# Attention with plain float32 values, one copy of the turned block by two engines, bias rows with the mask laid out, and the halo softmax in the V stage

## The chip, the cores and the metric

The kernel runs on the 8 cores of one Trainium2 chip, as one launch without collectives; each core computes 128 of the 1024 positions and keeps all it needs of the earlier ones. The metric is the device time of the slowest core in microseconds, the median of three executions. The trace is one profiled execution. Engines are named as in its rows: PE is TensorE's matmuls, PEld its weight loads, DVE is VectorE, ACT ScalarE, POOL GpSimd, SP SyncE, which issues the transfers.

## The reference

The network is two layers of a streaming encoder. The change lies in layer 0, in the attention half of its mixer:

```python
def chunked_rel_attention(q, k, v, qn_g, kn_g, rel_bias):
    # each frame attends to its own chunk of 64 and the 8 previous ones (a band of 576 keys)
    q = rms_norm(q.reshape(B, nc, CHUNK, ATT_HEADS, HEAD_DIM), qn_g)
    k = rms_norm(k.reshape(B, S, ATT_HEADS, HEAD_DIM), kn_g)
    s = jnp.einsum('bcqhd,bckhd->bchqk', q, kb) * (HEAD_DIM ** -0.5)
    s = jnp.where(valid, s + rel_bias[:, band_rel_index()], -1e30)
    p = jax.nn.softmax(s, axis=-1)
    o = jnp.einsum('bchqk,bckhd->bcqhd', p, vb)
```

There are 8 heads of width 64. The mixer joins the attention with a convolution branch (GLU, causal depthwise convolution of 31 taps, LayerNorm, SiLU) and applies one output projection. A gated feed-forward network, a gMLP layer and a second feed-forward network follow.

## The kernel before

Everything is float32 in and out. Matmuls of layer 0 and of the first feed-forward network split each operand into a high part, rounded to float32r, and a low part, the rest; `three` (line 625) issues the three products high x high, high x low and low x high. `both` (lines 636, 637) takes two products, high and low values against a moving tile that holds the high and the low probabilities side by side. Weights come as tiles of 128 x 1024, two per transfer (`load`, line 394), are rounded by ScalarE (1091) and the rest is taken by VectorE or POOL (1400, 491).

The order of the work of each engine is written out by hand, and engines meet only through semaphores. On PE, after the GLU, key and query tiles, comes the V stage: 28 steps g (4 weight tiles x 7 token tiles, 12 matmuls each), between which the roots (750), the convolution's mean (758) and variance (766, after step 21) are slipped in. ScalarE then takes the layer norm's root (1101, 1103), copies V out of the banks (1180) and applies SiLU (1219); VectorE centres and scales (1508, 1513).

Then come the 16 attention units s. A unit is one head of a pair and one of two query tiles of 128: pair s // 4, head s // 2 % 2, and own = s % 2, with 640 keys each. PE's loop issues in step s the scores of s, the transposes of s - 2 and the values of s - 3, and after the last scores the convolution half of the output blocks (`out_conv`). For a unit:

- POOL adds the mask row block to the bias that SP has brought (573; 16 transfers of 320 KB by line 420 into 3 slots, each slot free once VectorE's maximum of the unit three earlier is done);
- PE makes the scores in PS[s % 2]; VectorE adds the bias, negates and takes the minimum (1527);
- ScalarE takes the exponential with the row sums (1234); VectorE takes the reciprocal (1544) and scales (1546);
- PE transposes five blocks of 128 keys into PS[2] (834); ScalarE copies all 640 columns as the high part (1242), then VectorE subtracts for the low part (1550);
- PE takes 10 products of 256 columns in `values` (636, 637); ScalarE copies one half of the result (1251), VectorE adds the other (1557), ScalarE rounds (1256), and POOL subtracts for two units at once (545).

The values' high and low parts vh and vl are made per pair by ScalarE (1228) and POOL (540). For the 2 halo positions ahead of the own tiles, POOL clears and fills two query tiles in the middle of the units (551 to 566) and adds their mask (557); PE scores them after unit 15, one softmax of 16 rows x 576 keys follows (1538, 1234, 1546), then `halo_turn` (868), and at the very end 20 small products of 4 columns, `halo_values` (878), ahead of `out_conv(3)`. ScalarE and VectorE split them (1287, 1578). The output projection's attention half waits for all of it.

Of the kernel before, what the change touches and what calls it, by code (L numbers as in the profile page):

```python
# [25 lines left out]
P = 128  # L26
# [108 lines left out]
V_LOW_AT = (2, 5, 9, 13)  # L135

V_HIGH_AT = (2, 7, 11)
# [4 lines left out]
def program(nc, xw, wstream, params, bias, bsp, wsp, hbias, hmask, kmask, live, out):  # L142
    with ExitStack() as ctx:
# [30 lines left out]
        negmax = place("negmax", [P, 3])  # L174
        rsum = place("rsum", [P, 3])
        rinv = place("rinv", [P, 3])
# [16 lines left out]
        r_end = r_m + 4 * 2 * BANDW  # L193
# [8 lines left out]
        vh = [at(f"vh{i}", (r_hb, r_h)[i], [P, VT, P], F32R) for i in range(2)]  # L202
        vl = [at(f"vl{i}", (r_hb, r_h)[i] + 3584, [P, VT, P], F32R) for i in range(2)]
        cvh = at("cvh", r_h + 7168, [P, CB, MIX], F32R)
        hpt = at("hpt", r_h + 11296, [P, 5, 2 * NH])
        prob = at("prob", r_h + 11616, [P, 3, BANDW])
        hbm = at("hbm", r_h + 19296, [P, HKEYS])
        atl = at("atl", r_h + 21600, [P, NPAIR, MIX], F32R)
        osum = at("osum", r_h + 25728, [P, 2, 2, P])
        pt = [at(f"pt{i}", r_hb + 7168 + 5120 * i, [P, BANDW // P, 2, P], F32R) for i in range(2)]  # L210
        ath = at("ath", r_hb + 17408, [P, NPAIR, MIX], F32R)
        hs = at("hs", r_hb + 21536, [P, HKEYS])
# [42 lines left out]
        hqh = at("hqh", r_a, [P, NPAIR, P], F32R)  # L255
        hql = at("hql", r_a + 4 * NPAIR * P, [P, NPAIR, P], F32R)
# [10 lines left out]
        maskr = at("maskr", r_m, [P, 2, BANDW])  # L267
# [22 lines left out]
        par_in, const, mask_in, live_in = sem("par_in"), sem("const"), sem("mask_in"), sem("live_in")  # L290
# [13 lines left out]
        hb_in, hm_in, bm_ready, hbm_ready = sem("hb_in"), sem("hm_in"), sem("bm_ready"), sem("hbm_ready")  # L304
        sc_done, sc_seen, sc_max, hs_add = sem("sc_done"), sem("sc_seen"), sem("sc_max"), sem("hs_add")
        exp_done, p_inv, p_norm = sem("exp_done"), sem("p_inv"), sem("p_norm")
        pt_done, pt_hi, pt_lo = sem("pt_done"), sem("pt_hi"), sem("pt_lo")
        v_hi, v_lo, pv_done, o_hi, o_lo = sem("v_hi"), sem("v_lo"), sem("pv_done"), sem("o_hi"), sem("o_lo")
        o_cross, o_sum = sem("o_cross"), sem("o_sum")
        h_copy, h_done, ho_hi, ho_lo = sem("h_copy"), sem("h_done"), sem("ho_hi"), sem("ho_lo")  # L310
# [33 lines left out]

        def score_cols(n):
            return PS[n % 2][:].rearrange("p (a n) -> p a n", a=2)
# [24 lines left out]

# [15 lines left out]
        def _(sp):  # L388
# [21 lines left out]
            sp.dma_start(maskr[:], kmask).then_inc(mask_in, 16)  # L410
# [22 lines left out]
            sp.dma_start(hbm[0:2 * NH, :], hbias).then_inc(hb_in, 16)  # L433
            sp.dma_start(hs[0:2 * NH, :], hmask).then_inc(hm_in, 16)
# [7 lines left out]
            sp.wait_ge(o_lo, 2 * NPAIR)  # L442
            sp.wait_ge(ho_lo, 1)
# [43 lines left out]
        def _(pool):  # L487
# [50 lines left out]
            def v_low(p):  # L538
                pool.wait_ge(v_hi, p + 1)
                pool.tensor_tensor(vl[p % 2][:], vf[:, :, p * P:(p + 1) * P], vh[p % 2][:].bitcast(F32), ALU.subtract).then_inc(v_lo, 1)  # L540

            def o_low(p, own):
                pool.wait_ge(o_hi, 4 * p + own + 3)
                c = slice(2 + own * P, 2 + (own + 1) * P)
                pool.tensor_tensor(atl[:, p, c], osum[:, p % 2, own, :], ath[:, p, c].bitcast(F32), ALU.subtract).then_inc(o_lo, 1)

            def halo_queries():

                pool.wait_ge(ln_var, 1)  # L550
                pool.memset(hqh[:].bitcast(F32), 0.0).then_inc(hq_zero, 1)
                pool.memset(hql[:].bitcast(F32), 0.0).then_inc(hq_zero, 1)
                pool.wait_ge(hb_in, 16)
                pool.wait_ge(hm_in, 16)
                pool.wait_ge(k_lo, 2 * NPAIR)
                pool.wait_ge(hq_zero, 2)
                pool.tensor_tensor(hbm[0:2 * NH, :], hbm[0:2 * NH, :], hs[0:2 * NH, :], ALU.add).then_inc(hbm_ready, 1)
                pool.wait_ge(hbm_ready, 1)
                for p in range(NPAIR):
                    for i in range(2):  # L560
                        r, c = slice(64 * i, 64 * i + 64), slice(4 * p + 2 * i, 4 * p + 2 * i + 2)
                        if p or i:
                            pool.wait_ge(hq_in, 4 * p + 2 * i)
                        pool.tensor_copy(hqh[r, p, c], qh[r, p, 0:2].bitcast(F32)).then_inc(hq_in, 1)
                        pool.wait_ge(hq_in, 4 * p + 2 * i + 1)
                        pool.tensor_copy(hql[r, p, c], ql[r, p, 0:2].bitcast(F32)).then_inc(hq_in, 1)
                pool.wait_ge(hq_in, 4 * NPAIR)

            pool.wait_ge(mask_in, 16)
            for s in range(4 * NPAIR + 7):  # L570
                if s < 4 * NPAIR:
                    pool.wait_ge(bias_in[s % 3], 16 * (s // 3) + 16)
                    pool.tensor_tensor(bm[:, s % 3, :], bm[:, s % 3, :], maskr[:, s % 2, :], ALU.add).then_inc(bm_ready, 1)  # L573
                if s in V_LOW_AT:
                    v_low(V_LOW_AT.index(s))
                if s == 6:
                    pool.wait_ge(bm_ready, 7)
                    pool.wait_ge(v_lo, 2)
                    halo_queries()
                if s >= 9 and (s - 9) % 4 < 2:  # L580
                    o_low((s - 9) // 4, (s - 9) % 4)
# [39 lines left out]
        def _(pe):  # L621
# [146 lines left out]

            for q in range(4):
                t = T_V + q  # L770
                pe.wait_ge(*low_ready(t))
                for i in range(VT):
# [40 lines left out]
            def halo_scores():  # L813

                pe.wait_ge(hq_in, 4 * NPAIR)
                pe.wait_ge(sc_max, 4 * NPAIR - 1)
                for half in range(2):
                    c = slice(half * (HKEYS // 2), (half + 1) * (HKEYS // 2))
                    for p in range(NPAIR):
                        mm = three(PS[0][:, half * HALF:half * HALF + HKEYS // 2], (hqh, hql), (kh[p], kl[p]),  # L820
                                   (ALLP, p), (ALLP, c), p == 0, p == NPAIR - 1)
                mm.then_inc(sc_done, 1)

            def turn(s):
                pe.wait_ge(p_norm, s + 1)
                if s:

                    pe.wait_ge(pt_lo, s)
                else:

                    pe.wait_ge(ln_cent, CB)
                    pe.wait_ge(ln_ln, 1)
                for b in range(BANDW // P):
                    mm = pe.transpose(PS[2][:, b * P:(b + 1) * P], prob[:, s % 3, b * P:(b + 1) * P], ident[:])
                mm.then_inc(pt_done, 1)

            def values(s):
# [3 lines left out]
                if s >= 2:  # L841

                    pe.wait_ge(o_sum, s - 1)
# [953 lines left out]
```

## Time and profile before

| | us |
|---|---|
| median of three runs | 697.02 (695.61 to 698.16) |
| the profiled execution | 698.45 |
| its slowest core's span (core 0) | 696.7 |
| the spans of the eight cores | 690.9 to 696.7 |
| PE busy on that core | 655.8 (94%) |
| DVE, ACT, POOL busy | 379.1, 306.6, 230.8 |

### The profile page before, as it was taken

The numbers are of one execution on the slowest core, as the hardware profiler recorded it, in microseconds if no ns is written. First come the engines' busy times: TensorE is split into PE (matmuls) and PEld (weight loads), VectorE is DVE, ScalarE is ACT, GpSimd is POOL, SyncE is SP. The second block draws the span as 40 slices with busy tenths as digits, with TensorE's granted clock in tenths as the row PEclk, the third lists the DMA queues.
The fourth block names the chain that finished last, engine by engine and source line by source line (L and its number), as shares of the span: only waits on it lengthen the run. The fifth ranks groups of instructions, "written<-read, shape, count | busy, mean of one in ns | idle before, by whom it ended". The sixth has DMA issues, their size and how long they took to land.

```text
span 696.7 us, 11595 instructions; the slowest of 8 cores (690.9 to 696.7 us)
## 1 busy us (share of the span) xinstructions
PE 655.8 (94%) x4669; PEld 596.8 (86%) x4669; DVE 379.1 (54%) x700; ACT 306.6 (44%) x513; POOL 230.8 (33%) x237
## 2 busy tenths in 40 slices
PE   3769968999988999999999999989999999999998
PEld 3769856879877999999999999988899998887885
DVE  3695999753589618675555555573533302232232
ACT  5756122444756427755555555568341114111111
POOL 1659993300497014464444442251200010000000
PEclk9999996999899979999999999999999999999999
DMA  8934112302232215465555559853467795788830
GB/s 265 267 143 130 54 60 98 122 1 80 70 92 90 62 61 199 165 242 183 182 182 182 182 182 299 306 182 121 182 243 234 291 288 214 299 281 325 289 135 30
DMA packets 21844, 122.13 MB, mean 175 GB/s; under 512 B 2304, under 2 KB 5632, under 8 KB 8608
## 3 DMA queue, kind: packets, MB, share of 16 engines
q1 hardware_dynamic: 21792, 121.40, 51.1%
q8 instruction: 37, 0.61, 0.3%
q14 instruction: 15, 0.12, 0.1%
HBM read 120.86 MB, written 0.52 MB: 174 GB/s over the span
## 4 chain that ended last, share of the span: by engine, by line
PE 76%; DVE 12%; POOL 4%; ACT 3%; issue 2%; DMA 2%; SPq 0%; DVEq 0%; POOLq 0%; ACTq 0%
PE ps L625 44%; PE ps L654 15%; PE ps L942 5%; DVE acc L1454 5%; PE ps L1073 4%; DVE wl L1400 2%; POOL bm L573 2%; DMA raw<-wstream 2%; PE ps L750 1%; PE ps L878 1%; PE ps L1044 1%; POOL ssum L522 1%; ACT wh L1091 1%; DVE hlA L1425 1%; DVE hhA L1423 1%
## 5 line engine op out<-in xcount | busy, mean ns | idle before, releaser
L1091 ACT ACTIVATE wh<-raw 128x1024 fp32r<-128x1024 f32 x110 | 115.3, 1053 | 26.2 <-PE ps L625 17.3
L625 PE MATMUL ps<-hx,wh 128*128 128x258 f32 (+1 forms) x704 | 126.7, 282 | 0.0
L1400 DVE TENSOR_TENSOR wl<-raw,wh 128x1024 fp32r<-128x1024 f32 x83 | 108.2, 1307 | 28.2 <-ACT wh L1091 28.1
L625 PEld LDWEIGHTS ps<-hx,wh 128*128 128x128 f32 x704 | 108.2, 189 | 0.1
L491 POOL TENSOR_TENSOR wl<-raw,wh 128x1024 fp32r<-128x1024 f32 x27 | 65.7, 2434 | 119.5 <-ACT wh L1091 119.5
L625 PE MATMUL ps<-hx,wl 128*128 128x258 f32 (+1 forms) x352 | 98.7, 280 | 0.0
L654 PEld LDWEIGHTS ps<-hf,ring 128*128 128x128 f32 x704 | 81.6, 191 | 6.8 <-issue 6.7
L654 PE MATMUL ps<-hf,ring 128*128 128x130 f32 (+1 forms) x704 | 82.3, 275 | 0.0
L1334 ACT ACTIVATE tC<-tG,par 128x256 f32<-128x256 f32 (+1 forms) x44 | 24.1, 547 | 115.3 <-DVE tG L1628 115.2
L1628 DVE TENSOR_TENSOR tG<-ps,rstdN 128x258 f32<-128x258 f32 (+1 forms) x44 | 15.8, 359 | 97.7 <-PE ps L654 56.6
L625 PEld LDWEIGHTS ps<-hx,wl 128*128 128x128 f32 x352 | 66.7, 189 | 0.0
L625 PE MATMUL ps<-hhB,wh 128*128 128x288 f32 (+2 forms) x128 | 42.8, 334 | 19.5 <-DVE hlB L1417 11.3
L625 PE MATMUL ps<-hidh,wh 128*128 128x256 f32 x176 | 48.8, 277 | 0.8 <-DVE hidl L1621 0.8
L1454 DVE SCALAR_TENSOR_TENSOR acc<-a,par,acc 128x258 f32<-128x258 f32 x90 | 49.4, 619 | 0.0
L625 PE MATMUL ps<-hidl,wh 128*128 128x256 f32 x176 | 48.7, 277 | 0.0
L625 PE MATMUL ps<-hidh,wl 128*128 128x256 f32 x176 | 48.6, 276 | 0.0
L625 PEld LDWEIGHTS ps<-hhB,wh 128*128 128x128 f32 x128 | 26.9, 210 | 24.5 <-issue 14.5
L573 POOL TENSOR_TENSOR bm<-bm,maskr 128x640 f32<-128x640 f32 x16 | 28.9, 1811 | 53.0 <-DMA bm<-bias 52.9
L590 POOL TENSOR_TENSOR ssum<-ssum,sq 128x258 f32<-128x258 f32 (+2 forms) x21 | 14.2, 674 | 92.2 <-ACT sq L1390 79.3
L625 PE MATMUL ps<-wh,hx 128*128 128x512 f32 x128 | 40.9, 397 | 1.0 <-DVE hx L1585 1.0
L625 PE MATMUL ps<-hlB,wh 128*128 128x288 f32 (+2 forms) x128 | 41.4, 323 | 0.0
L625 PE MATMUL ps<-hhB,wl 128*128 128x288 f32 (+2 forms) x128 | 41.2, 322 | 0.0
(229 smaller groups left out, 1475.5 us busy)
## 6 DMA issues: line engine op xcount, KB each, us to landing
raw<-wstream SPq DMA_DIRECT2D x68, 1024.0 KB, 6.0
ring<-wstream SPq DMA_DIRECT2D x28, 1024.0 KB, 8.2
ringd<-wstream SPq DMA_DIRECT2D x7, 1024.0 KB, 6.1
bm<-bias SPq DMA_DIRECT2D x16, 320.0 KB, 2.9
xold<-xw SPq DMA_DIRECT2D x2, 896.0 KB, 16.4
xnew<-xw SPq DMA_DIRECT2D x4, 384.0 KB, 9.4
x<-xw SPq DMA_DIRECT2D x8, 129.0 KB, 2.9
raw<-wstream SPq DMA_DIRECT2D x2, 512.0 KB, 8.1
```

The source lines that it names most:

```text
L491: pool.tensor_tensor(wl[:, t % NW, :], raw[:, t // 2 % ND, t % 2 * 1024:(t % 2 + 1) * 1024], wh[:, t % NW, :].bitcast(F32), ALU.subtract). ...
L573: pool.tensor_tensor(bm[:, s % 3, :], bm[:, s % 3, :], maskr[:, s % 2, :], ALU.add).then_inc(bm_ready, 1)
L590: pool.tensor_tensor(ssum[:, c0:c1], ssum[:, c0:c1], sq[:, m % 2, c0:c1], ALU.add).then_inc(n_sum, 1)
L625: mm = pe.matmul(out, a_, b_, start=first and i == 0, stop=last and i == 2)
L654: mm = pe.matmul(out, native(n)[:, half * 1024 + k * P:half * 1024 + (k + 1) * P], hf[:, k, c0:], start=k == 0, stop=k == KB - 1)
L942: mm = pe.matmul(bank(4 + i), hidf[:, b % 2, :], down_tiles(b // 2)[:, b % 2 * 1024 + i * HALF:b % 2 * 1024 + (i + 1) * HALF], start=False ...
L1073: mm = pe.matmul(bank(m % 2, 0, OWN + 2), native(8 + m)[:, b * P:(b + 1) * P], u[:, b, :], start=b == 0, stop=b == GB - 1)
L1091: act.activation(wh[:, t % NW, :], raw[:, t // 2 % ND, t % 2 * 1024:(t % 2 + 1) * 1024], ACT.Copy).then_inc(w_hi, 1)
L1334: act.activation(tC[:, b % 2, 0:up_n], tG[:, b % 2, 2:2 + up_n], ACT.Identity, scale=col(dw + 2), bias=col(dw + 3)).then_inc(g_tap2, 1)
L1400: dve.tensor_tensor(wl[:, t % NW, :], raw[:, t // 2 % ND, t % 2 * 1024:(t % 2 + 1) * 1024], wh[:, t % NW, :].bitcast(F32), ALU.subtract).t ...
L1454: dve.scalar_tensor_tensor(out=acc[:, m, :], in0=a[:, m, k:k + MIX], scalar=col(C_CONVW + m * TAPS + k), in1=acc[:, m, :], op0=ALU.mult, o ...
L1628: dve.tensor_tensor(G, bank(b % 2, 0, gate_n), rstdN[:, g0:MIX], ALU.mult).then_inc(g_out, 1)
```

## The change

- Values: vf in plain float32 is the stationary operand, pt in plain float32 the moving one. `both`, vh, vl, the low half of pt and the summing of the two halves of the result are gone. A unit has five products of 128 or 130 columns.
- The turned block goes to banks 4 (three blocks) and 5 (two). ScalarE copies the left 384 columns and VectorE the right 256, each as soon as the transposes are done. In VectorE's order the right copy of s - 2 stands ahead of the scaling of s - 1.
- The result's high part is one ScalarE copy, its low part one VectorE subtraction per unit, straight from the bank.
- Bias: the host lays out one masked block of 128 x 640 per unit and core. The mask transfer and POOL's adds are gone; VectorE's maximum waits for the transfer.
- Halo: its bias rows are loaded at the start, masked. Its query tiles are small (80 columns), filled by POOL with 4 copies before the units. `halo_scores` comes after step 20 of the V stage, with 16 stationary columns, its softmax on VectorE and ScalarE between the layer norm's parts, and `halo_turn` after step 25. Its values have no products of their own beyond a 2-column one over the first 64 keys in every unit of own = 0: the other keys' probabilities are put by POOL as two columns ahead of pt[0] (`halo_columns`), so that those products have 130 columns.

The diff, cut to this:

```diff
+HALO_AT, HALO_TURN_AT = 20, 25
+LEFT = 3
...
-            sp.dma_start(maskr[:], kmask).then_inc(mask_in, 16)
+            sp.dma_start(hbm[0:2 * NH, :], hbias).then_inc(hb_in, 16)
...
-                sp.dma_start(bm[:, s % 3, :], bias[s // 2]).then_inc(bias_in[s % 3], 16)
+                sp.dma_start(bm[:, s % 3, :], bias[s]).then_inc(bias_in[s % 3], 16)
...
-            sp.wait_ge(o_lo, 2 * NPAIR)
-            sp.wait_ge(ho_lo, 1)
+            sp.wait_ge(o_lo, 4 * NPAIR)
...
+            pool.memset(hqh[:].bitcast(F32), 0.0)
+            pool.memset(hql[:].bitcast(F32), 0.0).then_inc(hq_zero, 1)
+            pool.wait_ge(hq_zero, 1)
+            pool.wait_ge(k_lo, 2 * NPAIR)
+            halo_queries()
+            def halo_columns(s):
+                p, r, own = unit(s)
+                c = 4 * p + 2 * (s // 2 % 2)
+                if s >= 2:
+                    pool.wait_ge(pv_done, s - 1)
+                pool.tensor_copy(pt[0][:, 0:4, 0:2], hpt[:, 1:5, c:c + 2]).then_inc(pt_halo, 1)
+            pool.wait_ge(h_copy, 2)
+            pool.wait_ge(w_used, T_OUT)
+            for s in range(0, 4 * NPAIR, 2):
+                halo_columns(s)
...
+                    if g == HALO_AT:
+                        halo_scores()
                     if g == VAR_AT:
                         conv_var()
+                    if g == HALO_TURN_AT:
+                        halo_turn()
...
             def turn(s):
                 pe.wait_ge(p_norm, s + 1)
                 if s:
-                    pe.wait_ge(pt_lo, s)
+                    pe.wait_ge(pt_left, s)
+                    pe.wait_ge(pt_right, s)
...
                 for b in range(BANDW // P):
-                    mm = pe.transpose(PS[2][:, b * P:(b + 1) * P], prob[:, s % 3, b * P:(b + 1) * P], ident[:])
+                    mm = pe.transpose(turned(b), prob[:, s % 3, b * P:(b + 1) * P], ident[:])
...
             def values(s):
...
-                    pe.wait_ge(o_sum, s - 1)
+                    pe.wait_ge(o_lo, s - 1)
+                else:
+                    pe.wait_ge(h_copy, 2)
+                blocks, o, h = BANDW // P, bank(6 + s % 2), 2 * (1 - own)
+                f = slice(p * P, (p + 1) * P)
                 for b in range(blocks):
-                    mm = both(bank(6 + s % 2, 0, 2 * P), (vh[p % 2], vl[p % 2]), pt[s % 2][:, b, :, :].rearrange("p a n -> p (a n)"),
-                              (ALLP, 1 + own + b), b == 0, b == blocks - 1)
+                    if own == 0 and b == blocks - 1:
+                        c = 4 * p + 2 * (s // 2 % 2)
+                        pe.matmul(o[:, 0:2], vf[0:64, 0, f], hpt[0:64, 0, c:c + 2], start=False, stop=False)
+                        h = 0
+                    c0 = 0 if own or b < blocks - 1 else 2
+                    mm = pe.matmul(o[:, c0:c0 + P + h], vf[:, 1 + own + b, f], pt[own][:, b, c0:c0 + P + h], start=b == 0, stop=b == blocks - 1)
...
+            act.wait_ge(h_max, 1)
+            act.activation(hprob[0:2 * NH, :], hprob[0:2 * NH, :], ACT.Exp, scale=-1.0, bias=negmax[0:2 * NH, 3:4],
+                           accum_out=rsum[0:2 * NH, 3:4]).then_inc(h_exp, 1)
...
+            def p_left(s):
                 act.wait_ge(pt_done, s + 1)
                 if s >= 2:
                     act.wait_ge(pv_done, s - 1)
-                act.activation(pt[s % 2][:, :, 0, :], PS[2][:, 0:BANDW].rearrange("p (b n) -> p b n", n=P), ACT.Copy).then_inc(pt_hi, 1)
+                h = pt[s % 2].shape[2] - P
+                act.activation(pt[s % 2][:, 0:LEFT, h:h + P], bank(4, 0, LEFT * P).rearrange("p (b n) -> p b n", n=P), ACT.Copy).then_inc(pt_left, 1)
...
+            def p_right(s):
+                dve.wait_ge(pt_done, s + 1)
+                if s >= 2:
+                    dve.wait_ge(pv_done, s - 1)
+                h = pt[s % 2].shape[2] - P
+                dve.tensor_copy(pt[s % 2][:, LEFT:, h:h + P], bank(5, 0, BANDW - LEFT * P).rearrange("p (b n) -> p b n", n=P)).then_inc(pt_right, 1)
...
+            def o_low(s):
+                dve.wait_ge(o_hi, s + 1)
+                dst, src = head_rows(s)
+                dve.tensor_tensor(atl[dst], src, ath[dst].bitcast(F32), ALU.subtract).then_inc(o_lo, 1)
             for s in range(4 * NPAIR + 4):
                 if s < 4 * NPAIR:
                     maxima(s)
-                if 1 <= s <= 4 * NPAIR + 1:
-                    divide(s - 1)
-                if s == 4 * NPAIR:
-                    halo_maxima()
                 if 2 <= s < 4 * NPAIR + 2:
-                    p_low(s - 2)
-                if 4 <= s < 4 * NPAIR + 4:
-                    o_add(s - 4)
+                    p_right(s - 2)
+                if 1 <= s <= 4 * NPAIR:
+                    divide(s - 1)
+                if s >= 4:
+                    o_low(s - 4)
```

## Rows read from the trace of the kernel before

**Rows 1.** The list of cores: span of the profiled execution and mean granted clock of TensorE.

```profile
core 0: 696.7 us, clock 0.975
```

**Rows 2.** TensorE's timeline: start us, us, engine line op names shapes xcount.

```profile
180.43 0.41 PE L625 MATMUL ps<-kh,qh 64*128 64x320 f32 x1
...
189.59 0.56 PE L636 MATMUL ps<-pt,vh 128*128 128x256 f32 x1
...
200.96 0.41 PE L625 MATMUL ps<-kh,qh 64*128 64x320 f32 x1
...
203.91 0.41 PE L625 MATMUL ps<-kh,qh 64*128 64x320 f32 x1
...
233.77 0.29 PE L625 MATMUL ps<-kh,hqh 128*128 128x288 f32 x1
...
236.97 0.71 PE L834 MATMUL ps<-ident,prob 128*128 128x128 f32 x5
...
256.46 0.42 PE L625 MATMUL ps<-ath,wh 128*128 128x258 f32 x1
```

**Rows 3.** The chain of waits: start us, us, what it goes over.

```profile
68.75 8.50 DVE acc L1454 x14
...
170.12 1.75 PE ps L766 x8
...
186.17 3.26 DMA bm<-bias
...
189.50 1.56 POOL bm L573
...
202.20 4.83 POOL bm L573 x3
...
243.47 0.38 PE ps L868 x5
...
246.54 0.12 PE ps L637
246.66 7.22 PE ps L878 x40
```

**Rows 4.** Windows of core 0: busy us of each engine, clock, DMA share, GB/s.

```profile
186.00:190.00 4.00, 4.00 (x17) 3.34 (x16) 3.48 (x9) 1.81 (x5) 3.42 (x3) 0.50 0.46 147
200.00:210.00 10.00, 8.06 (x57) 6.98 (x55) 7.78 (x17) 7.54 (x17) 9.48 (x14) 1.00 0.35 99
220.00:230.00 10.00, 8.41 (x51) 7.65 (x52) 9.07 (x18) 4.65 (x12) 5.37 (x5) 0.83 0.18 57
256.50:259.50 3.00, 3.00 (x16) 3.00 (x16) 0.22 (x1) 0.00 (x0) 1.10 (x1) 0.52 0.69 273
```

**Rows 5.** Waits from 180 to 262 us: who waited for whom, us in all, times, longest.

```profile
PE ps L834 <- DVE pt L1550: 5.0, 6, 1.4
```

**Rows 6.** VectorE's groups by form, 181 to 231 us: busy us, mean ns, idle before.

```profile
L1546 DVE TENSOR_SCALAR prob<-prob,rinv 128x640 f32<-128x640 f32 x14 | 15.3, 1096 | 0.5
L1527 DVE CUSTOM_DVE_ANT_0 prob<-ps,bm 128x640 f32<-128x640 f32 x15 | 12.3, 820 | 11.4 <-PE ps L625 9.0 <-POOL bm L573 2.4
```

**Rows 7.** VectorE's timeline at the end of the stage.

```profile
233.20 0.55 DVE L1546 TENSOR_SCALAR prob<-prob,rinv 128x640 f32<-128x640 f32 x1
...
237.42 0.75 DVE L1538 CUSTOM_DVE_ANT_0 prob<-ps,hbm 16x576 f32<-16x576 f32 x1 [1.67 <-PE ps L625]
```

**Rows 8.** TensorE's timeline in the second layer: plain float32 records of 130 columns.

```profile
546.25 14.48 PE L1073 MATMUL ps<-u,ring 128*128 128x130 f32 x128
560.57 7.33 PE L1073 MATMUL ps<-u,raw 128*128 128x130 f32 x64
```

**Rows 9.** Window of the halo values alone (line 878): busy us of PE and PEld, clock.

```profile
246.60:248.60 2.00, 2.00 (x16) 1.95 (x16) 1.00 0.00 0
```

**Rows 10.** ScalarE's timeline: the root's exponential, and the halo's.

```profile
173.69 0.42 ACT L1103 ACTIVATE ptmp<-ptmp 128x258 f32<-128x258 f32 x1
...
238.44 0.78 ACT L1234 ACTIVATE prob<-prob,negmax 16x576 f32<-16x576 f32 x1
```

More of the change, by code:

```diff
@@ L133, with program @@
 ROOTS_AT, MEAN_AT, VAR_AT = 5, 17, 21
-V_LOW_AT = (2, 5, 9, 13)
-V_HIGH_AT = (2, 7, 11)
+HALO_AT, HALO_TURN_AT = 20, 25
+LEFT = 3
 TAPS_BESIDE = [14] * NPAIR + [4] * NPAIR
-def program(nc, xw, wstream, params, bias, bsp, wsp, hbias, hmask, kmask, live, out):
+def program(nc, xw, wstream, params, bias, bsp, wsp, hbias, live, out):
     with ExitStack() as ctx:
@@ L569, in _ @@
[L569 to L581, printed above, removed]
+            def halo_queries():
+                for i in range(2):
+                    r = slice(64 * i, 64 * i + 64)
+                    for src, dst in ((qh, hqh), (ql, hql)):
+                        mm = pool.tensor_copy(dst[r].rearrange("p a (b c) -> p a b c", c=4)[:, :, 0, 2 * i:2 * i + 2],
+                                              src[r, :, 0:2].bitcast(F32))
+                mm.then_inc(hq_in, 1)
@@ L767, in conv_var, with halo_scores, halo_turn @@
                 mm.then_inc(ln_var, 1)
+            def halo_scores():
+                pe.wait_ge(hq_in, 1)
+                pe.wait_ge(k_norm, 3 * NPAIR)
+                for half in range(2):
+                    c = slice(half * (HKEYS // 2), (half + 1) * (HKEYS // 2))
+                    for p in range(NPAIR):
+                        mm = three(PS[3][0:2 * NH, half * HALF:half * HALF + HKEYS // 2],
+                                   [h[:].rearrange("p a b -> p (a b)") for h in (hqh, hql)], (kh[p], kl[p]),
+                                   (ALLP, slice(4 * NPAIR * p, 4 * NPAIR * (p + 1))), (ALLP, c), p == 0, p == NPAIR - 1)
+                mm.then_inc(h_score, 1)
+            def halo_turn():
+                pe.wait_ge(h_norm, 1)
+                for b in range(5):
+                    c0, n = (0, 64) if b == 0 else (64 + P * (b - 1), P)
+                    mm = pe.transpose(bank(6, b * nq, (b + 1) * nq)[0:n], hprob[0:nq, c0:c0 + n], ident[0:nq, 0:nq])
+                mm.then_inc(h_turn, 1)
             for q in range(4):
@@ L811, in scores @@
                 mm.then_inc(sc_done, 1)
[L813 to L822, printed above, removed]
             def turn(s):
@@ L1548, in p_low @@
[L1548 to L1557 removed]
+                dve.tensor_scalar(prob[:, s % 3, :], prob[:, s % 3, :], rinv[:, s % 3:s % 3 + 1], None, ALU.mult).then_inc(p_norm, 1)
@@ L1773, in lay_out @@
         known = np.arange(WIN) + OWN * c >= WIN - OWN
-        kmask = np.zeros((P, 2, BANDW), np.float32)
-        kmask[:CHUNK, :, BANDW - CHUNK:] = MASKED
-        kmask[CHUNK:, :, :CHUNK] = MASKED
+        unseen = np.zeros((P, 2, BANDW), bool)
+        unseen[:CHUNK, :, BANDW - CHUNK:] = True
+        unseen[CHUNK:, :, :CHUNK] = True
         for own in range(2):
-            kmask[:, own, ~known[64 + P * own:64 + P * own + BANDW]] = MASKED
-        hmask = np.zeros((2 * NH, HKEYS), np.float32)
-        hmask[:, ~known[:HKEYS]] = MASKED
-        cores.append({"xw": c_(xT[:, OWN * c:OWN * c + WIN]), "hmask": hmask, "kmask": kmask,
+            unseen[:, own, ~known[64 + P * own:64 + P * own + BANDW]] = True
+        bias_c = np.where(unseen.transpose(1, 0, 2)[None], np.float32(MASKED), bias[:, None]).reshape(2 * NH, P, BANDW)
+        hbias_c = np.where(known[:HKEYS], hbias, np.float32(MASKED))
+        cores.append({"xw": c_(xT[:, OWN * c:OWN * c + WIN]), "bias": c_(bias_c), "hbias": c_(hbias_c),
                       "live": known[MIX0:].astype(np.float32), **shared})
```

202 lines of the change are left out of this document (57 added, 145 removed).

## The prediction

> **What bounds the kernel now.** I read the list of cores first, then the windows, then the chain of waits, and last TensorE's timeline through the attention. The profiled execution took 698.45 us and its slowest core spanned 696.7 [rows 1]; the median of the three runs is 697.02, 1.4 below. The sum below is made against 698.45 and 1.4 is taken off at the end. About 0.3% (2 us) is what a measurement of this kernel can tell from no change.
>
> The change touches the attention, which starts on TensorE with the first scores at 180.43 and ends where the output projection first reads the attention half, at 256.46 [rows 2]: 76.0 us. Five stretches make it up. The ramp, from the first scores to the first values product at 189.59: 9.2 us. The middle, up to the transposes of unit 14 at 236.97: 47.4, of which 3.2 are the halo scores (from 233.77). The tail up to the halo values at 246.66: 9.7, with 0.38 of halo transposes in it [rows 2, 3]. The halo values: 7.2 for 40 matmul records of 4 columns, with nothing beside them on PE. The convolution part of output block 3, 12 matmuls: 2.6, at half the clock. The clock stays at 0.52 over the next window too [rows 4], and costs 3.0 x 0.48 = 1.4 more, so the attention and what it leaves behind cost 77.4 us.
>
> In the middle a unit that waits for nothing takes PE 2.95 us (scores at 200.96 to scores at 203.91). Twelve of those and one values product (1.3) are 36.7; 47.4 less 3.2 is 44.2. So 7.5 us of the middle are waits and low clock. The chain says whose: at 186.17 it goes over a bias DMA, POOL's mask add (1.56 us each, 16 of them) and later three mask adds in a row of 4.83 us behind the halo queries [rows 3]; PE waits 5.0 us for VectorE's second copy of the turned block, pt [rows 5]. While POOL is 9.48 of 10 us busy [rows 4], VectorE's scaling of prob has a mean of 1.10 us [rows 6]; it takes 0.55 at 233.20, where POOL is idle [rows 7].
>
> **The change, part by part.**
> Values in plain float32. Before, 10 matmuls of 256 columns, 0.12 us each in the chain [rows 3]: 1.19 us. After, 5 products of 128 or 130 columns. The late layers run this form: a plain float32 product leaves two records, and 128 records of 130 columns go from 546.25 to 560.57, 0.112 us each [rows 8]. So 10 x 0.112 = 1.12, and 0.07 is saved. Half of the units get a 2-column product with the 64-row tile as well. The nearest row is the halo values at full clock: 16 records in 2.00 us, 0.125 each [rows 9]; two of them are 0.25, per unit 0.13 on average. A unit is 2.95 - 0.07 + 0.13 = 3.01 us. PE's work hardly changes: the form of the product is no gain by itself. Against this stands a rule of the Trainium skill (TensorE: Matmul & The Clock Gate, Back-to-back issue gap): issue gaps of N / 2.4 GHz + 2.5 ns, here some 57 ns for a record of 130 columns. By it the ten records would take 0.57 us instead of 1.12, and 16 units 8.8 us less than in my sum; the 0.112 of the trace is about two such passes, and I take the row.
>
> The vh and vl copies, the mask adds (16), POOL's halo queries in mid-stage and its atl subtractions go. All their cost was in waits, so they are priced in the 7.5 below. The mask add's cover was POOL's own queue; SP still issues 16 bias transfers of the same size, and VectorE now waits for each itself, with scores, maximum and all behind it. A slot is free three units ahead, 3 x 3.0 us; the transfer that stands in the chain took 3.26 [rows 3]. Only unit 3, whose transfer waits for w_used, can be late: 0 to 1 us, in the ramp. The mask transfer at the start goes: at most one transfer's 3.26 for what is queued behind it, at least 0; I take 0 because the chain there runs over VectorE's taps (8.50 for 14 of them at 68.75 [rows 3]), and keep 0.5 for the range.
>
> The turned block is copied once, 384 columns by ScalarE and 256 by VectorE at the same time, where the second copy used to follow the first. On VectorE a unit is then: maximum 0.82 and its read, reciprocal, scaling 0.55 with POOL idle, right copy, o_low. For the right copy no row exists: at most 0.82, the maximum's 640 columns from PSUM [rows 6], at least 256/640 of it, 0.33; nearer to the lower end by its size, 0.4. o_low of 130 columns lies between 0.17 and 0.82 by the same row, I take 0.3. With 0.3 for the reciprocal and the maximum's read that is 2.4 us, under 3.01: 0.6 us of slack a unit. The right copy stands ahead of the scaling of the next unit, so behind it wait that scaling, the next transposes and, through PE's order, the next scores. ScalarE: exponential 0.8, left copy 0.5, o_high 0.3: far from the bound. POOL keeps eight tiny halo column copies; values of even units wait for them, and they are free two units ahead: 0.
>
> The halo softmax moves into the V stage, where PE is the bound. PE issues there the 24 score matmuls (3.20) and 5 transposes (0.38): +3.6, the same as what leaves the middle and tail. SP's hbias load goes from the middle to the start. On ScalarE the halo exponential (0.78 [rows 10]) is behind the layer norm's root, on VectorE the halo maximum (0.75 [rows 7]) is ahead of the layer norm's scaling. PE asks for the result at step 25. The variance sum ended at 171.87 and the root at 174.11 [rows 3, 10]: 2.2 us. Then come VectorE's four multiplications, beside the exponential: 258 of 640 columns at the maximum's rate, 0.33 each, 1.3. Reciprocal and scaling are no more than 0.9, the maximum's 0.75 and a start: 4.4 us in all. PE has four token tiles of 12 x 0.12 = 1.44 in between (steps 22 to 25), 5.8. Slack 1.4: I take 0, bounds 0 to 1.5. The halo values go (7.2), and the last convolution block runs at full clock: 12 x 0.12 = 1.5 with the entry. Next late there is o_low of the last unit (about 1 us after its product), under those 1.5.
>
> The waits. With POOL out of the way the middle could lose all 7.5 of waits and clock; I keep 2.5, a third, because VectorE's slack is thin and the window at 220 to 230 shows how a wait also costs clock (0.83 [rows 4]). Bounds 0 and 7.5. The ramp: its clock is 0.50 from 186 to 190 [rows 4], 2 us lost; without that and with 0.4 off the serial copy it is 6.8, as before it is 9.2. PE still idles there for the first softmax, so the middle: 8.0.
>
> **The sum.** After: V stage 3.6 + ramp 8.0 + twelve units and a values product 37.5 + waits 2.5 + tail 9.7 - 0.4 + 0.1 = 9.4 + last block 1.5 = 62.5 us. Before: 77.4. Gain 14.9; 698.45 - 14.9 = 683.6; less 1.4: 682. Behind 259 the stages are PE-bound and all transfers hang on work done, so they move along. Best ends: ramp 6.8, waits 0, start 0.5: 677.5. Worst: ramp 9.2, waits 7.5, halo stall 1.5: 689.6.
>
> **Rivals.**
> The waits stay (0.15): VectorE's chain of maximum, right copy, scaling sets the rhythm where POOL did. For: 0.6 us slack is little, bias waits now sit in VectorE's queue. Against: a unit's VectorE work falls by nearly a whole second copy and 0.5 of stretched scaling. 682 + 5 = 687.
> Clock and rhythm both hold (0.12): no idle long enough for the clock to fall. For: it held at 1.00 from 200 to 210 in spite of waits. 678.5.
> The halo chain is late in the V stage (0.04): stall of up to 3 us: 685.
> By the page's rule above, a record of 130 columns takes 57 ns because a record is one pass (0.02): 682 - 8.8 = 673. The rows of 0.112 speak against it.
> The time does not move (0.02): waits of 0.9 us a unit come with the right copy. 697.
> Slower (0.03): a unit goes in full series: with one turned buffer, PE's transposes wait for the scaling, which stands behind the right copy, which waits for the last transposes. As estimates from the rows above: scores, transposes and values 3.0, maximum with read 0.9, right copy 0.4, reciprocal and scaling 0.75: 5.1 us a unit, 16 x 2.1 = 33 more than my sum: 715. It decides from a unit of about 4.0 us, 1.0 over mine. Against: three prob slots and two score banks let maximum and exponential run ahead.
>
> **How the numbers follow.** My forecast has 0.62, 682 us. The range 677.5 to 689 holds it, the clock case, the waits case and the late halo: it takes in the bounds above. Faster by over 0.3%: 0.62 + 0.15 + 0.12 + 0.04 + 0.02 = 0.95; within: 0.02; slower: 0.03.
>
> **What would show each step.** Values records of 128 and 130 columns, ten a unit, 0.112 apart, and no product of 4 columns between the last values and the last convolution block; the latter at clock 1.00. PE's wait for VectorE's pt copy small, VectorE's scaling near 0.55. Halo scores for 3.2 us ahead of the variance sum with no idle at step 25. Scores 3.0 us apart. Wrong would be: scores 3.4 or more apart, PE idle in the V stage, bias transfers as what VectorE waits for, or a clock of 0.5 in mid-stage.

## The result, and the profile after

The changed kernel takes 688.07 us (median of 8 runs, 686.67 at the least; the kernel before 697.93 of 8): ratio 0.9861, 95% interval 0.9845 to 0.9877, so 9.9 us faster. The forecast was 682, a gain of 14.9: the gain came out 5.0 short and the time 6.1 above, near the upper end of the range. In some runs the cores of one die were at a lower clock from start to end; such runs are left out of the ratio and the comparisons below, and where no other was left (the mask adds) the cores of the other die are compared.

The list of cores, for the profiled execution of 688.97 us; it answers to [rows 1]:

```profile
core 0: 684.9 us, clock 0.977
core 1: 682.6 us, clock 0.977
core 2: 687.2 us, clock 0.975
...
core 6: 680.8 us, clock 0.987
core 7: 682.8 us, clock 0.980
```

All eight do the same work, and they are 6.4 us apart. Up to 2.7 of that is there when the attention begins (first scores at 181.09 us on core 3, at 183.76 on core 7). The slowest, core 2, has the lowest clock. Its TensorE timeline in the middle of the attention, as [rows 2] (start, duration, engine, line, operation):

```profile
205.71 0.41 PE L613 MATMUL ps<-kh,qh 64*128 64x320 f32 x1
...
206.77 0.77 PE L835 MATMUL ps<-ident,prob 128*128 128x128 f32 x5
207.38 1.28 PE L857 MATMUL ps<-pt,vf 128*128 128x128 f32 x10
208.59 0.41 PE L613 MATMUL ps<-kh,qh 64*128 64x320 f32 x1
...
210.26 1.06 PE L857 MATMUL ps<-pt,vf 128*128 128x130 f32 x8
211.25 0.38 PE L854 MATMUL ps<-hpt,vf 64*128 64x2 f32 x2
211.56 0.49 PE L857 MATMUL ps<-pt,vf 128*128 128x128 f32 x2
211.98 0.41 PE L613 MATMUL ps<-kh,qh 64*128 64x320 f32 x1
```

An odd unit takes 208.59 - 205.71 = 2.88 us, an even one, with the 2-column product, 211.98 - 208.59 = 3.39: a mean of 3.14 where 3.01 was forecast. TensorE's whole list of waits from 178 to 262 us:

```profile
PE ps L835 <- DVE prob L1501: 1.9, 1, 1.9
PE ps L900 <- POOL wspr L582: 0.2, 1, 0.2
```

The 5.0 us for pt of [rows 5] are gone, on every core; one wait is left in the attention, for the first softmax. VectorE of core 2 from 183 to 233 us, as [rows 6]:

```profile
L1493 DVE CUSTOM_DVE_ANT_0 prob<-ps,bm 128x640 f32<-128x640 f32 x15 | 12.4, 824 | 18.0 <-PE ps L613 17.9
L1501 DVE TENSOR_SCALAR prob<-prob,rinv 128x640 f32<-128x640 f32 x13 | 7.2, 554 | 0.5
L1509 DVE COPY pt<-ps 128x256 f32<-128x256 f32 x13 | 5.5, 422 | 1.7 <-PE ps L835 1.7
```

The scaling has gone from 1096 to 554 ns, the right copy is 422, and VectorE now waits 18 us for TensorE's scores. The end of the stage on TensorE, as the last of [rows 2]:

```profile
245.14 1.28 PE L857 MATMUL ps<-pt,vf 128*128 128x128 f32 x10
246.18 0.37 PE L613 MATMUL ps<-cvh,wh 128*128 128x258 f32 x1
...
247.58 0.28 PE L613 MATMUL ps<-cvh,wl 128*128 128x258 f32 x1
247.70 0.28 PE L613 MATMUL ps<-ath,wh 128*128 128x258 f32 x1
```

No halo values stand between, and the last convolution block runs at full clock: 1.52 us. But the windows of core 2 (busy us of each engine, granted clock, DMA share, GB/s) show where the missing gain is:

```profile
182.00:186.00 4.00, 3.65 (x23) 3.01 (x22) 1.67 (x4) 2.65 (x7) 0.19 (x1) 1.00 0.09 14
186.00:190.00 4.00, 2.35 (x10) 2.02 (x11) 2.50 (x7) 2.89 (x7) 0.00 (x0) 0.75 0.60 183
190.00:194.00 4.00, 4.00 (x18) 3.44 (x16) 1.88 (x5) 1.33 (x4) 0.00 (x0) 0.50 0.40 131
194.00:198.00 4.00, 4.00 (x16) 3.43 (x17) 0.83 (x2) 0.00 (x0) 0.19 (x1) 0.50 0.02 4
...
202.00:206.00 4.00, 4.00 (x20) 3.63 (x20) 2.17 (x6) 1.46 (x4) 0.15 (x1) 0.62 0.29 82
206.00:210.00 4.00, 4.00 (x30) 3.50 (x30) 2.32 (x7) 1.57 (x4) 0.04 (x1) 1.00 0.28 76
```

TensorE idles once, from 185.78 to 187.65, falls to the lower level (1.2 GHz) at 188 and stays there to 205 although it is busy all the time: some 17 records in 4 us instead of 30. That is 17 us at half speed, 8.5 us lost at most. On the other cores the low stretch lasts 7 to 17 us. What it fell behind stands in the timeline of core 2, all engines, some rows:

```profile
184.44 0.08 DVE L1493 DVE_READ_ACCUMULATOR2_ANT negmax<- 128x1 f32 x1
184.60 1.28 ACT L1213 ACT_TABLE_LOAD   x1 [1.34 <-DVE negmax L1493]
185.89 0.83 ACT L1213 ACTIVATE prob<-prob,negmax 128x640 f32<-128x640 f32 x1
187.04 0.55 DVE L1501 TENSOR_SCALAR prob<-prob,rinv 128x640 f32<-128x640 f32 x1
187.65 1.04 PE L835 MATMUL ps<-ident,prob 128*128 128x128 f32 x5 [1.87 <-DVE prob L1501]
```

ScalarE stands idle for 1.34 us and only then, behind the first maximum, loads the table for the exponential. TensorE has no more to do in that time. By the Trainium skill (ScalarE: Activation LUTs, What ACT_TABLE_LOAD costs) a load takes some 1283 ns; the trace agrees, with 1.28.

The measure for all that follows is the attention stretch of each core, from the first scores to the first product that reads the attention half, in us, with the time at half clock between 180 and 260 us behind it (worked out from windows of 4 us):

| kernel | stretch, cores 0 to 7 | mean | half clock, least and most |
|---|---|---|---|
| before | 76.0 73.3 75.2 76.7 75.6 75.2 75.5 74.4 | 75.2 | 13.6, 20.6 |
| after | 62.9 60.0 65.2 65.2 60.6 62.1 60.6 60.0 | 62.1 | 6.8, 17.0 |
| after, again | 59.9 59.1 62.1 60.6 60.0 60.6 62.1 65.2 | 61.2 | 3.4, 17.0 |
| table loaded early | 56.4 57.9 56.5 57.9 59.2 58.0 56.4 56.5 | 57.3 | 0, 6.9 |
| idle filled | 57.7 on each | 57.7 | 0, 0 |
| table early, idle filled | 56.4 to 56.5 on each | 56.4 | 0, 0 |

Before to after the mean falls by 13.2. The halo scores and transposes moved into the V stage, where TensorE waits for nothing: from the convolution's mean to the first scores it takes 21.67 us in place of 17.97, 3.7 more. That leaves 9.5 net, and 9.9 is what the medians show.

### The profile page after: what moved, and what is told of

It reads as the page before. It is cut to its first block, busy times and chain, and to the rows that moved or that the text cites. A ratio compares the mean times of both kernels' runs of the same rounds, so it can differ in the third digit from the quotient of the medians.

```text
span 687.2 us, 11485 instructions; the slowest of 8 cores (680.8 to 687.2 us)
## 1 busy us (share of the span) xinstructions
PE 653.2 (95%) x4645; PEld 592.4 (86%) x4645; DVE 365.3 (53%) x698; ACT 293.9 (43%) x491; POOL 187.8 (27%) x204
## 4 chain that ended last, share of the span: by engine, by line
PE 83%; DVE 10%; DMA 2%; ACT 1%; POOL 1%; issue 1%; SPq 0%; POOLq 0%; DVEq 0%; ACTq 0%
PE ps L613 48%; PE ps L642 16%; PE ps L926 6%; DVE acc L1411 5%; PE ps L1057 4%; PE ps L857 3%; DVE wl L1357 2%; PE ps L835 2%; DMA raw<-wstream 2%; PE ps L738 1%; PE ps L1028 1%; POOL ssum L526 1%; DVE hhA L1380 1%; DMA wspr<-wsp 1%; DVE hlA L1382 1%
## 5 line engine op out<-in xcount | busy, mean ns | idle before, releaser
L1580 DVE SCALAR_TENSOR_TENSOR tC<-tG,par,tC 128x256 f32<-128x256 f32 (+1 forms) x44 | 22.0, 499 | 26.4 <-ACT tC L1291 26.4
```

The source lines that it names most:

```text
L1580: dve.scalar_tensor_tensor(out=C, in0=tG[:, b % 2, 1:1 + up_n], scalar=col(dw + 1), in1=C, op0=ALU.mult, op1=ALU.add).then_inc(g_tap1, 1)
```

## The experiments

**The same kernel again.** No edit.

> The changed kernel once more, for a second profile of its eight cores. Theory (the clock): in the first profile three cores stayed at half the clock for 13.6 to 17 us from about 187 us on, the other five for 6 to 10 us, against 6 to 10 us on all eight before the change; the slowest core is one of the long ones. The stretches should again differ from core to core and the slowest core should again be one with a long stretch; time 688 +- 1.5. Rival (the length belongs to fixed cores, or the time is set by something else): the same three cores are long, or the slowest core has a short stretch.

688.73 us (688.11 to 689.15, 4 runs). Now core 7 is the slowest, with 65.2 us of stretch and 17.0 at half clock, and core 2, slowest in the first profile, has 62.1 and 10.2. In the four runs of this set the slowest core was 7, 6, 2 and 5. So the length of the low stretch belongs to no core. The kernel's time is the slowest of eight draws, and in both profiles at least one core drew 17.0 us (2 and 3 in the first, 7 in the second).

**The table ahead of the maximum.** ScalarE runs one exponential of a single column behind the halo copies:

```
             act.activation(hpt[:, 1:5, :], bank(6, nq, 5 * nq)...
+            act.activation(vroot[:, 0:1], epsc[:, 0:1], ACT.Exp)
```

> One tiny exponential of a constant column is put on ScalarE right after the halo copies, so that the table of the exponential is loaded (1.28 us) before VectorE's first maximum is done and not after. Theory (the load stands in the ramp's path, ScalarE's load began 0.07 us after the maximum): the first exponential starts 1.2 us earlier, TensorE's idle time ahead of the first transposes falls from 1.9 to 0.7 us, and the time falls by 1.2 us, to 686.9, and by up to 5 more if the clock no longer falls: 682 to 687. Rival (the ramp is bound elsewhere, by the bias of unit 3 or by the scores): time unchanged, 688.

683.13 us (682.96 to 683.75 in four of five runs). From core 4, the slowest:

```profile
186.88 1.33 PE L835 MATMUL ps<-ident,prob 128*128 128x128 f32 x5 [0.64 <-DVE prob L1502]
```

The idle fell from 1.9 to 0.6 us, and four of eight cores did not leave the full clock at all; the others spent 3.4 to 6.9 us at half clock. The load itself accounts for 1.2 us; the rest of the gain of 4.9 (against the first set) or 5.6 (against the runs above) goes with the clock.

**The idle filled.** 14 products whose result nobody reads, ahead of the first transposes; the table is loaded late as before:

```
             def turn(s):
+                if s == 0:
+                    for i in range(14):
+                        pe.matmul(bank(7, 0, 256), kh[0][:, 0:P], kl[0][:, 0:256], start=True, stop=True)
                 pe.wait_ge(p_norm, s + 1)
```

> 14 matmuls of 256 columns whose result nobody reads are put on TensorE ahead of the first transposes, into the 1.9 us in which it waits for the first softmax (14 x 0.12 = 1.7 us at full clock). Nothing else is changed. Theory (the idle time lets the clock fall, and the fall costs 3 to 8 us a core): the clock stays at 1.00 on most cores from 184 to 200, and the time falls by 3 to 7 us, to 681 to 685. Rival (the clock falls for another reason, such as transposes and 64-row scores, or its fall costs nothing on the slowest core): the clock falls as before, time 688 to 689.

681.93 and 682.59 us (two runs). Core 0:

```profile
185.89 1.94 PE L827 MATMUL ps<-kl,kh 128*128 128x256 f32 x14
187.83 0.77 PE L838 MATMUL ps<-ident,prob 128*128 128x128 f32 x5
188.52 0.42 PE L613 MATMUL ps<-kh,qh 64*128 64x320 f32 x1
```

The first transposes start 5.15 us after the first scores, and in the changed kernel 5.14 (core 0), and all windows of all eight cores from 176 to 256 us show clock 1.00. The stretch is 57.68 us on every core. Nothing else changed, so 57.68 is the changed kernel at full clock and its 60.0 to 65.2 are 2.3 to 7.5 us of low clock. That the fall follows from the idle is shown here by work that does nothing else than end it. It also speaks against the rival in which the change to the transposes sets the fall off, as that change is still there.

**Without the 2-column products.** The part of the 64-row tile in the halo columns' values is left out:

```
-                        pe.matmul(o[:, 0:2], vf[0:64, 0, f], hpt[0:64, 0, c:c + 2], start=False, stop=False)
```

> Leaves out the 8 products of 2 columns, so the halo rows lack the first 64 keys. The changed kernel's even units take 3.39 us from scores to scores, the odd ones 2.89. Theory (the 2-column product costs 0.50 us with the changes of shape around it, not the 0.25 of two records): even units fall to 2.89, time 8 x 0.5 = 4.0 us less, 684. Rival (the 130 columns or the rhythm of the pair cost it): even units fall by 0.25 only, time 2 us less, 686.

682.31 us (681.84 to 682.99, 3 runs), with 3.4 to 10.2 us at half clock on its cores. Price and clock are mixed here; the pair of kernels at full clock, below, parts them.

**Scaling ahead of the right copy.** On VectorE the scaling of unit s-1 goes ahead of the right copy of unit s-2:

```
-                if 2 <= s < 4 * NPAIR + 2:
-                    p_right(s - 2)
                 if 1 <= s <= 4 * NPAIR:
                     divide(s - 1)
+                if 2 <= s < 4 * NPAIR + 2:
+                    p_right(s - 2)
```

> The changed kernel with VectorE's scaling of unit s-1 ahead of its right copy of unit s-2. Theory (VectorE is no bound in the middle, it has about 0.5 us of slack a unit at a period of 3.14 us): the period stays at 3.39 and 2.88, the time stays at 688 within 2 us. Rival (VectorE's order sets the rhythm): TensorE waits for the right copy by about 0.4 us a unit, 5 to 7 us more, 693 to 695.

687.56 us (684.44 to 689.14, 3 runs), the stretch 59.1 to 62.1, scores to scores 3.39 and 2.89 us as before. TensorE's only wait on core 2 is the one for the first softmax, 1.9 us. VectorE's order sets nothing: its slack is real. That speaks against the rival in which VectorE becomes the bound, and with it against the slower case.

**Mask adds away, in the kernel before.** The masks lie in the bias rows; POOL's adds and the mask transfer go, all else stays:

```
-                    pool.tensor_tensor(bm[:, s % 3, :], bm[:, s % 3, :], maskr[:, s % 2, :], ALU.add).then_inc(bm_ready, 1)
...
-                dve.wait_ge(bm_ready, s + 1)
+                dve.wait_ge(bias_in[s % 3], 16 * (s // 3) + 16)
```

> The kernel before with one part of the change alone: the masks are in the bias rows already, so POOL's 16 mask adds and the mask transfer go; values, copies and the halo softmax stay as they were. Theory (the middle's waits and low clock were POOL's mask adds behind its other work, and VectorE's copies stretched beside POOL): waits of some 3 to 4 us go, 694 to 695. Rival (the second copy of the turned block by VectorE sets the waits, POOL's adds are hidden): within 1 us of the kernel before, 697 to 699. Second rival (all waits hang on the adds): 7.5 us less, 690.

Its six runs give no time to compare, only cores 0 to 3 of its profile: the stretch is 72.1, 74.1, 74.2 and 74.1 us, before 76.0, 73.3, 75.2 and 76.7. So it ran again:

> The same kernel as bias_only (mask adds gone from the kernel before, nothing else), since its runs were disturbed. From the undisturbed cores of that run: first scores to first product on the attention half 72.1 to 74.3 us against 73.3 to 76.7 before, and TensorE's waits for pt 2.8 us in 2 waits against 5.0 in 6. The mask adds are then worth 1.5 to 2.5 us and this is 695.5 to 696.5. The theory of the first expectation (694 to 695) and the rival (697 to 699) stand as before.

One run, 695.10 us, where the kernel before had 696.23 to 698.89 in the same set (697.91 in the middle of six); cores 0, 1, 6 and 7 of the profile: 74.2, 74.1, 72.1, 74.1. Over these eight cores of the two profiles the mean is 73.6 against 75.2 before: 1.6 us for the stretch, and 2.8 for the time, by one run alone. TensorE's wait list of core 0, of the first of the two:

```profile
PE ps L828 <- DVE pt L1544: 2.8, 2, 1.5
PE ps L828 <- DVE prob L1540: 1.6, 1, 1.6
```

and VectorE's scaling there, which had a mean of 1096 ns in [rows 6]:

```profile
L1540 DVE TENSOR_SCALAR prob<-prob,rinv 128x640 f32<-128x640 f32 x16 | 12.3, 767 | 0.6
```

The waits for pt are 2.8 to 3.3 us on these eight cores, 4.0 to 5.5 on the eight of the kernel before: the adds were under half of them. What is left ends on VectorE's second copy of the block; that copying in two halves is what ended it was not tried by itself. The fall of the clock at 220 to 230 is absent on all eight, the ones of the ramp and at the halo values stay.

**Halo values cut, in the kernel before.** One of 20 products is left (output rows of the halo columns incomplete):

```
-                for p in range(NPAIR):
-                    for b in range(5):
...
+                mm = pe.matmul(bank(4, 0, 4), vf[0:64, 0, 0:P], hpt[0:64, 0, 0:4], start=True, stop=True)
```

> The kernel before with 1 of its 20 four-column halo products; the output rows of the two halo columns are left incomplete, nothing else changes. Theory (the halo values stood bare on TensorE's path, 7.2 us, and the low clock behind them cost 2.5 more): 19/20 of 7.2 is 6.9, and with the clock up to 9.4: 688.5 to 691. Rival (the last units' copies and o_low are late behind them, so that part of the stretch was cover): 693 to 695, with an idle of 3 us or more in its place.

690.41 us (690.18 to 691.68), 7.5 less than the 697.93 of the first set and 5.9 less than the one run of the kernel before in this set (696.35); the stretch has a mean of 68.3, 7.0 less. Core 2 at 248 us, first before, then without the halo values:

```profile
248.00:252.00 4.00, 4.00 (x21) 3.96 (x21) 0.33 (x2) 1.41 (x3) 0.00 (x0) 0.56 0.00 0
252.00:256.00 4.00, 4.00 (x23) 4.00 (x23) 0.36 (x2) 0.00 (x0) 0.93 (x1) 0.59 0.70 262
```

```profile
248.00:252.00 4.00, 4.00 (x36) 4.00 (x35) 1.85 (x5) 2.50 (x7) 0.66 (x2) 1.00 0.37 120
```

Before, TensorE has no idle here, only 40 records of 4 columns, and the clock falls during them or right behind on all eight cores; without them it does on none. This one part of the change carries most of its gain. For 19 of 20 products with the clock of the last block (1.1) and behind it (1.4) the prediction's prices make 9.4, and 7.5 came: the row of 40 takes 7.2 us on core 0, from which the price was read, and is shown with 5.3 to 7.7 on the eight. By the pace of [rows 9], 40 records at full clock would be 5.0; the rest of the 7.2 is low clock. Other falls stay, and at 220 to 230 the clock falls on five cores here, on four before.

**Table early and idle filled.** Both edits on the changed kernel, with 5 filler products in the 0.64 us that were left.

> The changed kernel with ScalarE's exponential table loaded ahead of the first maximum and 5 filler products (256 columns, plain float32, 0.139 us each by the 14 that took 1.94) in what is left of TensorE's idle before the first transposes (0.64 us). Theory (the clock falls because TensorE idles ahead of the first transposes, and the rest of the attention needs no clock reserve): no core falls to 0.50 between 184 and 208, the first transposes start at about 186.9 and the time is that of the filled kernel (681.9) less the 1.3 us by which the table is early: 680 to 681, all spans within 3 us of each other. Rival (the fall is set off by the change from wide products to transposes, not by the idle): half of the cores fall as with the early table alone (4 of 8), and the median is 683.

681.28 us (680.47 to 682.06, 6 runs), 6.8 under the changed kernel and the fastest here that computes all of it; the spans are 676.3 to 679.5. Core 2:

```profile
186.60 0.85 PE L827 MATMUL ps<-kl,kh 128*128 128x256 f32 x5
187.30 0.77 PE L838 MATMUL ps<-ident,prob 128*128 128x128 f32 x5
...
189.85 1.06 PE L860 MATMUL ps<-pt,vf 128*128 128x130 f32 x8
```

The stretch is 56.44 to 56.46 us on every core, 1.2 under the filled kernel with the late table, and no core leaves the full clock. The 3.2 us by which the spans still differ arise ahead of the attention (first scores at 180.80 to 184.06).

**The same without the 2-column products.**

> The kernel with the early table and the 5 filler products, here without the 2-column product of the even units (the part of the 64-row tile in the values of the halo columns is left out). The clock should hold, so that this is the price of those products alone. Theory (a 2-column product costs 0.51 us, the difference of even and odd units, 3.39 and 2.88, in all 8 even units): the stretch from the first scores to the first product on the attention half goes from 56.45 to 52.4 us, the time from 681.3 to 677.2. Rival (0.25 each as forecast, the rest of the 0.51 stays, being the 130th column and the start of an accumulation): 54.4 and 679.3.

677.59 us (677.13 to 678.43); ratio to the kernel before 0.9723, interval 0.9691 to 0.9756. The stretch is 52.70 to 52.72 on seven cores. Core 2:

```profile
207.37 1.28 PE L859 MATMUL ps<-pt,vf 128*128 128x130 f32 x10
208.58 0.41 PE L613 MATMUL ps<-kh,qh 64*128 64x320 f32 x1
...
210.25 1.28 PE L859 MATMUL ps<-pt,vf 128*128 128x128 f32 x10
211.46 0.41 PE L613 MATMUL ps<-kh,qh 64*128 64x320 f32 x1
```

Both kinds of unit take 2.88 us. 56.45 - 52.70 = 3.75 us for eight products: 0.47 each, of which the product itself is 0.31 (two records) and the rest is the slower pace of the two records behind it (0.42 for them, 0.24 in an odd unit). Core 4 is the exception that the fill theory must own (54.0 us of stretch, 3.4 at half clock): its clock fell between 184 and 188 us although TensorE was busy throughout.

```profile
184.00:188.00 4.00, 4.00 (x18) 3.48 (x19) 2.64 (x9) 2.21 (x7) 0.00 (x0) 0.64 0.64 175
```

**The idle filled in the kernel before.** 11 filler products ahead of its first transposes.

> The kernel before with 11 filler products (1.53 us) in TensorE's idle of 1.57 us ahead of the first transposes. Theory (the idle there is what the clock falls behind; the fall behind the halo values is another and stays): full clock from 184 to 200, 3.4 to 6.8 us of low-clock loss gone on each core, 0.50 at 248 to 256 as before; 698 less 4 is 694. Rival (in the kernel before the copies by POOL and VectorE set the pace of the first units anyway, so that a full clock turns into waits for pt): 696 to 698, with PE idle in 188 to 200. If the ramp falls all the same, the idle is not the cause.

Ratio to the kernel before 1.0023, interval 0.9980 to 1.0066: no gain, where 4 us were expected and no gain was the rival. The ramp holds its clock on six of eight cores; on cores 5 and 6 it falls between 180 and 184 us without an idle. But later waits grow: for pt 6.1 to 7.3 us on the eight cores, before 4.0 to 5.5. Core 3:

```profile
204.33 1.30 PE L837 MATMUL ps<-ident,prob 128*128 128x128 f32 x5 [2.86 <-DVE pt L1553]
```

It waits 2.86 us for pt where POOL's mask adds and the second copy are late, and the clock falls there instead (0.50 from 204 to 212). In the kernel before, a full clock in the ramp only brings TensorE sooner to the wait; here the filler does not pay as long as that wait is there.

## Why the prediction was right in its sign and 5 us off in its size

The terms, against the filled kernel (core 0, full clock) and the slowest core of the changed one:

| term | forecast | full clock | core 2 |
|---|---|---|---|
| ramp | 8.0 | 7.7 | 9.1 |
| middle, units and a values product | 37.5 | 39.3 | 39.3 |
| waits and low clock of the middle | 2.5 | 0 | 6.1 |
| tail | 9.4 | 9.2 | 9.2 |
| last convolution block | 1.5 | 1.5 | 1.5 |
| sum | 58.9 | 57.7 | 65.2 |

**What failed: the ramp's clock.** The step was "without that and with 0.4 off the serial copy it is 6.8 [...] so the middle: 8.0", with 2.5 for waits and clock in the middle. The prediction saw that TensorE would still idle ahead of the first transposes, but took the low clock to be over with the 4 us from 186 to 190 that [rows 4] show. It lasted 7 to 17 us in the profile after (3.4 to 17 in the second), and before the change it had lasted 7 to 10 in the ramp, which windows of the other cores would have shown. On the slowest core it cost 7.5 us (65.2 less 57.7; 1.4 in the ramp and 6.1 in the middle), where the forecast had 3.7 for all of it (1.2 and 2.5). A clock of 0.5 in mid-stage was one of the prediction's own signs of being wrong, and it came. The 6.8 for a ramp at full clock was not to be had either: it is 7.7 in the filled kernel. The 2 us that the prediction took for the low clock there were too many; the kernel before with its idle filled has a ramp of 8.6 us on core 0 at full clock, in place of 9.2.

The stretch of core 2 is thus 6.3 over the forecast: 3.8 low clock, 0.9 the ramp at full clock, 1.8 the 2-column products, less 0.2 in the tail. The whole execution is 5.4 over it (688.97 less 683.6), as core 2 here came to the convolution's mean 1.6 us earlier than core 0 did before (160.84 for 162.46), and what stands behind the stretch took 0.7 more than forecast (439.5 for 440.2 less 1.4).

**Missed in part: the 2-column product.** Priced 0.25 by [rows 9], it costs 0.51 in the timeline and 0.47 by experiment, so some 1.8 us more over the stretch. The nearest row had the like following the like; here a 64-row product of 2 columns stands among products of 128 rows, and its successors slow as well. The odd unit came out exact, 2.88 (2.95 less 0.07).

**Right: the waits.** The waits for pt went altogether, and 0 stood at the better bound. With the mask adds alone gone, 2.8 of 5.0 were left on core 0.

**Right in the main: the halo values.** They are 7.2 in the sum, with 1.1 of clock in the last block and 1.4 behind it. With 19 of 20 gone the stretch lost 7.0, where 6.8 and 1.1 were to be had, and the time 7.5.

**Right: the V stage,** 3.7 us longer for 3.6. TensorE of core 2 has no idle at the halo transposes:

```profile
177.19 0.51 DVE L1480 TENSOR_SCALAR hprob<-hprob,rinv 16x576 f32<-16x576 f32 x1
...
179.06 0.45 PE L773 MATMUL ps<-ident,hprob 16*64 16x16 f32 x5
```

The probabilities are there at 177.70 and asked for at 179.06: slack 1.36, forecast 1.4. The right copy (0.42 for 0.4) and o_low (0.29 for 0.3) came out as estimated.

**The form of the product is worth next to nothing,** as said. From the first of the ten records to the next scores an odd unit takes 1.21 us (207.38 to 208.59), 0.121 for a record. The kernel before takes 1.36 there and 0.52 from the transposes to the first record, core 0:

```profile
202.03 0.77 PE L834 MATMUL ps<-ident,prob 128*128 128x128 f32 x5
202.55 0.36 PE L636 MATMUL ps<-pt,vh 128*128 128x256 f32 x1
```

Now that step takes 0.61 (206.77 to 207.38), so 0.06 of the 0.07 stays. The rule of the Trainium skill weighed in the prediction (TensorE: Matmul & The Clock Gate, Back-to-back issue gap; 57 ns for a record, by the gap of a product on its own) does not hold here; the trace shows twice that. What may pace the records is the other half of each, the weight load, whose ten fill the same time (core 2 of the last kernel without the 2-column products); no run tries it:

```profile
207.26 1.20 PEld L859 LDWEIGHTS ps<-pt,vf 128*128 128x128 f32 x10
```

By the Trainium skill (TensorE: Matmul & The Clock Gate, LDWEIGHTS (loading the stationary operand)) a load takes its columns divided by 1.2 GHz whatever its rows, 107 ns for 128; the trace's 120 is near it. It also fits that a product of 2 columns, which loads 128 columns too, costs no less than one of 128.

**The rivals.** Of "the waits stay" the time came about (687), not the mechanism. "Clock and rhythm both hold" gave 678.5, and the filled kernel, in which they do hold, is at 681.9 and 682.6; 1.8 of the difference is the 2-column products and 0.9 the ramp. What no rival held is a low clock that outlasts its cause by many times, with the time set by the worst of eight cores.

**The range.** That 688.07 lies within 677.5 to 689 is in part luck: its upper part was made of waits for pt and a halo stall, which did not come, and the low clock and the 2-column products used up that room. The ends are also added up a little off: the bounds named there make about 678 and 690, where 677.5 and 689.6 stand.

What stays open: why the low stretch is 3 us on one core and 17 on another with the same idle before it, and why three of the 32 cores of the filled kernels fell while busy. The values in the old form inside the new kernel, and the copy in two halves inside the old one, were not tried.

## What to carry to other kernels

When the time is the slowest core's, price a clock loss by the longest low stretch on any core of the profile, not by that of the one core that was read. Look for single idles on TensorE like the 1.9 us here, ahead of dense work: load the exponential's table before the first operand is there and fill the rest with products that nobody reads; in the kernel before, with a wait behind them, they gave nothing. Count a product of a few columns as a full one, and look for what it does to its neighbours: here 0.47 us for one of 2 columns.

## What was not expected of the hardware

One idle of 1.87 us was followed by 3.4 to 17 us at the 1.2 GHz level on all 32 cores of four profiles (the changed kernel twice, without the 2-column products, scaling first), with TensorE busy throughout; with the idle at 0.64 four of eight cores kept 2.4 GHz, with 0 (and filler) 23 of 24, and 6 of 8 in the kernel before. A row of 40 records of 4 columns without an idle had the clock fall on eight of eight cores, and at that place none fell when they were gone. A table load was not begun while ScalarE waited 1.34 us for its first operand. VectorE's scaling of 640 columns takes 0.55 us with POOL quiet, 0.77 with its adds gone and 1.10 with them.
